# Swapping the weight split and the product sum at the head of each VectorE step

## The chip, the cores and the metric

One Trainium2 chip, eight cores, one program on all of them: each core takes 136 of the 1088 frames and reads all the weights itself. The metric is device microseconds of the slowest core. Engines: PE is TensorE (its weight loads are PEld), DVE is VectorE, ACT is ScalarE, POOL is GpSimd; SP issues every transfer.

## The reference

One layer of a streaming encoder in float32, D = 2048, E = 1024:

```python
h = rmsnorm(x, norm_g)
xa, za, v, bg, cg, zb, ga, gb = split(h @ w_in)          # 10240 columns
ya = (pool_mixer(xa) @ w_mix) * pool_scale * silu(za)    # trailing means over 2/4/8/16 frames
yb = bg * causal_conv3(cg * v) * silu(zb)
merged = sigmoid(ga + b) * (ya @ w_proj_pool) + sigmoid(gb + b) * (yb @ w_proj_conv)
y = rmsnorm(x + merged @ w_out, final_norm_g)
```

## The kernel before

Tokens lie along the free axis, channels on the 128 partitions. The weights come in units of 128 x 2048 float32 (1 MB, 128 output columns) and four small ones for the mix (0.25 MB), 114 through one loop and two in quarters at the start. A step makes two units (256 output columns). There are 60 steps: four groups of ZA, ZB, XA, CG, V, MIX, BG; then eight times GA, GB, AB; then eight times OUT.

To keep float32 accuracy, each unit passes through three engines. SP loads it into one of six `raw` buffers. ACT copies it to `hi` (four buffers, rounded). DVE subtracts, `lo = raw - hi` (four buffers, bf16): that is `weights_lo`, line 703. PE multiplies `hi` by the high and the rest part of the tokens (line 322), then `lo` by the tokens in bf16 (line 327). The two halves of a product stand beside each other in PSUM. ACT copies the second half out (`copy_low`, line 520, tile `low_sum`), and DVE adds them (`sum_product`, lines 713, 716 and 717), which raises `product_summed`.

All waits are on semaphores, written by hand, and each engine goes through its own list in order:

- SP (line 295) waits before the load of unit w until `lo` of unit w - 6 is made.
- ACT, in the pass after step s - 1: `copy_low` of step s - 1, `hi` of the first unit of step s + 2, its older operand work (`late`), the activation of step s - 1 (`post`), `hi` of the second unit of s + 2. For OUT, `post` stands ahead of both units. Units are so two steps ahead on ACT and one step ahead on DVE. `hi` of w waits for `lo` of w - 4.
- DVE, in iteration s: `post_1` of step s - 1 (the sum and, by kind, more: the window differences of XA, the gate products of AB, the residual of OUT), `weights_lo` of the first unit of step s + 1, `late` of step s - 2 (rest parts of operands such as `d_op`, `ya_op`, `yb_op`, `m_op`, line 725), `post_2` of s - 1, `weights_lo` of the second unit, `post_3`, and after V the taps. `weights_lo` of w waits for `hi` of w and for PE to have ended unit w - 4.
- PE runs the steps in order. It waits for `hi` and `lo` of each unit, for the operands of MIX, AB and OUT, and for a place in PSUM (four pairs of banks, free once the product four back is summed).

After the last AB the merge (line 763) and its rest part `m_op` (line 725) are in `post_1`, since OUT's first step needs them.

Of the kernel before, what the change touches and what calls it, by code (L numbers as in the profile page):

```python
# [57 lines left out]
def hybrid_stream_step(nc, x_t, consts_in, w_in, w_mix, w_proj, w_out, y_t, pool_tails_out, conv_tails_out):  # L58
# [49 lines left out]
    def units_done(kind, i):  # L108

        return UNITS_OF[STEP["AB" if kind in ("PA", "PB") else kind, i]][-1] + 1  # L110
# [16 lines left out]
    with ExitStack() as ctx:  # L127
# [6 lines left out]
        def f32(a):  # L134
            return a.bitcast(F32)
# [134 lines left out]
        def hi_count(n):  # L270

            return 2 * len(W_CHUNKS) + n - 1
# [423 lines left out]
        def _(dve):  # L696
            def weights_lo(w):
                cols = UNITS[w][1]
                dve.wait_ge(hi_made, hi_count(w))
                if w >= R_LO:  # L700

                    dve.wait_ge(unit_done, w - R_LO + 1)
                nc.vector.tensor_tensor(lo[:, w % R_LO, 0:cols], raw[:, w % R_RAW, 0:cols],  # L703
                                        f32(hi[:, w % R_HI, 0:cols]), ALU.subtract).then_inc(lo_made, 1)

            def sum_product(kind, i, dst, at_b=None):


                n, w = PRODUCT[kind, i], width(kind)
                high, low = ps[n % R_PS][:, :, 0:w], low_sum[:, n % 2, :, 0:w]  # L710
                dve.wait_ge(low_copied, n + 1)
                if at_b is None:
                    nc.vector.tensor_tensor(dst, high, low, ALU.add).then_inc(product_summed, 1)  # L713
                else:
                    n_a = w - SEG_B
                    nc.vector.tensor_tensor(dst[:, :, 0:n_a], high[:, :, 0:n_a], low[:, :, 0:n_a], ALU.add)  # L716
                    nc.vector.tensor_tensor(dst[:, :, at_b:at_b + SEG_B], high[:, :, n_a:w], low[:, :, n_a:w], ALU.add) \
                        .then_inc(product_summed, 1)

            def wait_sum(kind, i):  # L720
                dve.wait_ge(product_summed, PRODUCT[kind, i] + 1)
# [5 lines left out]
            def differences(i):  # L727

                window_steps = sum(k + 2 for k in range(i))

                a_end = xe[:, :, SEG_A:SEG_A + HALO]
                state = const("state_pool", 2 * i * HALO, 2 * HALO).rearrange("p (c n) -> p c n", c=2)
                nc.vector.scalar_tensor_tensor(xe[:, :, HALO + SEG_A:XE_B], a_end, const("keep"), state,
                                               ALU.mult, ALU.add).then_inc(xe_made, 1)
                dve.wait_ge(xe_made, i + 1)

                src = xe
                for k in range(i + 1):
                    half, m = 2 ** k, 2 ** (k + 1) - 1
                    dst = window[k % 2]  # L740
                    nc.vector.tensor_tensor(dst[:, :, m:XE_N], src[:, :, m:XE_N], src[:, :, m - half:XE_N - half],  # L741
                                            ALU.add).then_inc(window_step, 1)
                    window_steps += 1
                    dve.wait_ge(window_step, window_steps)
                    src = dst

                ratio = const("ratio", i * POOL_BUF, POOL_BUF).rearrange("p (c n) -> p c n", c=1)
                start = src[:, :, HALO:HALO + POOL_BUF]
                nc.vector.tensor_tensor(start, start, ratio.broadcast_to([P, 2, POOL_BUF]), ALU.mult) \
                    .then_inc(window_step, 1)  # L750
                dve.wait_ge(window_step, window_steps + 1)
                if i > 0:

                    dve.wait_ge(d_bf_made, i)
                for at, n, to in ((HALO, SEG_A, 0), (XE_B, SEG_B, SEG_A)):
                    d = nc.vector.scalar_tensor_tensor(diff[:, :, to:to + n], src[:, :, at:at + n], 1.0 / WINDOWS[i],
                                                       xe[:, :, at:at + n], ALU.mult, ALU.subtract)
                d.then_inc(diff_made, 1)

            def merge(i):  # L760

                dve.wait_ge(branch_gated, 2 * i + 2)
                nc.vector.tensor_tensor(branch[0][:, :, :], branch[0][:, :, :], branch[1][:, :, :], ALU.add) \
                    .then_inc(merged, 1)

            def merged_lo(i):
                operand_lo(m_op[:, 2 * i:2 * i + 2, :, :], branch[0][:, :, :], m_hi_made, i + 1, m_lo_made)

            def post_1(kind, i):

                c0 = 2 * i
                if kind == "XA":
                    if i > 0:

                        dve.wait_ge(pool_tails_copied, i)
                    sum_product(kind, i, xe, XE_B)
                    wait_sum(kind, i)
                    differences(i)
                if kind in ("ZA", "ZB"):
                    own = (za if kind == "ZA" else zb)[:, :, :]  # L780
                    sum_product(kind, i, own)
                    if i == 0:
                        r = rstd[:, HALO:TOK].rearrange("p (k n) -> p k n", k=1).broadcast_to([P, 2, MAIN])
                        wait_sum(kind, i)
                        nc.vector.tensor_tensor(own, own, r, ALU.mult).then_inc(early_scaled, 1)
                if kind == "CG":
                    sum_product(kind, i, cg[:, :, :])
                if kind == "MIX":
                    sum_product(kind, i, mixed[:, :, :])
                if kind == "V":  # L790
                    sum_product(kind, i, v[:, :, :])
                if kind == "BG":
                    if i > 0:

                        dve.wait_ge(yb_bf_made, i)
                    sum_product(kind, i, bg[:, :, :])
                if kind in ("GA", "GB"):
                    sum_product(kind, i, gate[("GA", "GB").index(kind)][:, :, :])
                if kind == "AB":
                    if i > 0:  # L800

                        dve.wait_ge(m_bf_made, i)
                    for b, name in enumerate(("PA", "PB")):
                        sum_product(name, i, branch[b][:, :, :])
                    for b, name in enumerate(("PA", "PB")):
                        wait_sum(name, i)
                        dve.wait_ge(gate_sigmoid[b], 2 * i + 2)
                        own = branch[b][:, :, :]
                        nc.vector.tensor_tensor(own, own, gate[b][:, :, :], ALU.mult).then_inc(branch_gated, 1)
                    if i == NJ - 1:  # L810
                        merge(i)
                        merged_lo(i)
                if kind == "OUT":
                    if i > 0:

                        dve.wait_ge(res_scaled, 2 * i)
                    n = PRODUCT[kind, i]
                    dve.wait_ge(unit_done, units_done(kind, i))
                    add_residual(res[:, :, :], ps[n % R_PS][:, :, 0:MAIN], ps[n % R_PS][:, :, MAIN:2 * MAIN],
                                 x[:, c0:c0 + 2, HALO:TOK], i + 1)  # L820
# [67 lines left out]
            def add_residual(dst, high, low, source, count):  # L888

                nc.vector.tensor_tensor(dst, low, source, ALU.add).then_inc(residual_added, 1)  # L890
                dve.wait_ge(residual_added, count)
                nc.vector.tensor_tensor(dst, high, dst, ALU.add).then_inc(product_summed, 1)
# [82 lines left out]
            for s in range(1, NS + 1):  # L975
                after = STEPS[s - 1]
                before = STEPS[s - 2] if s > 1 else None
                units = units_ahead(s, 1)
                if after == ("OUT", NJ - 1):
                    last_out()  # L980
                    break
                post_1(*after)
                for w in units[:1]:
                    weights_lo(w)
                if before:
                    late(*before)
                post_2(*after)
                for w in units[1:]:
                    weights_lo(w)
                post_3(*after)  # L990
                if before and before[0] == "V":
                    add_taps(before[1])
# [78 lines left out]
```

## Time and profile before

| | |
|---|---|
| median of 3 runs | 402.28 us (401.22 to 411.07) |
| span of the profiled execution, slowest core (core 7) | 396.8 us |
| spans of the eight cores | 382.9 to 396.8 us |
| busy in that span: PE, DVE, ACT | 357.4, 337.0, 294.2 us |
| busy share of the DMA engines, in 40 slices | 0.9 in nearly all |
| mean rate of the transfers | 307 GB/s |

The span runs from the first to the last instruction of a core; the runs' times also hold what lies around it, 5.5 us if the median is set against this span. The time of the profiled execution itself is not listed apart from its span. PE, DVE and the transfers are all nearly full over the whole span, so shares do not name the bound; it is read by stage. The start goes to about 33 us, the four groups from there to 203 us, the gates and branches (GA, GB, AB) to 338 us, the OUT steps to 387 us, and the rest is the last norm and the stores. In the timeline a row with xN joins N instructions, and what stands in brackets is how long the engine sat idle before it and what ended that.

### The profile page before, as it was taken

The page shows a single profiled execution, that of the slowest core. Times are in us where ns is not written, and L with a number is a line of the kernel's source. Part 1 is how long each engine was busy: PE and PEld are TensorE (multiplying, and loading weights), DVE is VectorE, ACT ScalarE, POOL GpSimd, SP SyncE. Part 2 cuts the span into 40 slices and gives each one's busy share as a digit, 9 for nine tenths or more (in the row PEclk, how much of TensorE's full clock was granted, in tenths as well). Part 3 has the DMA queues.
Part 4 walks back from the last instruction along what each step waited for, and adds up shares of the span by engine and source line. Part 5 has one row for each costly group of instructions (what it writes and reads, how often), then busy time and mean ns, then how long its engine had stood idle before and what let it go on. Part 6 is the DMA issues. An engine that isn't in the chain of part 4 may idle for free.

```text
span 396.8 us, 8590 instructions; the slowest of 8 cores (382.9 to 396.8 us)
## 1 busy us (share of the span) xinstructions
PE 357.4 (90%) x3644; PEld 347.3 (88%) x3644; DVE 337.0 (85%) x344; ACT 294.2 (74%) x363; POOL 6.0 (2%) x10
## 2 busy tenths in 40 slices
PE   3687899899989799979969999999999999899992
PEld 2586899899979699969969999999999999899991
DVE  2976898989897998979789889889788989999974
ACT  4689877876877777766887867887778777697840
POOL 4100000000000000000000000000000000000000
PEclk9989999999999999999989999999999999999997
DMA  7999699998999799979999999999999999999903
GB/s 179 279 341 343 230 320 327 341 338 297 296 330 335 282 302 326 332 255 301 328 341 334 351 344 341 343 344 312 329 344 342 334 346 342 343 339 295 347 0 114
DMA packets 20870, 121.70 MB, mean 307 GB/s; under 512 B 2400, under 2 KB 4704, under 8 KB 6752
## 3 DMA queue, kind: packets, MB, share of 16 engines
q1 hardware_dynamic: 20832, 121.15, 91.9%
q8 instruction: 29, 0.48, 0.5%
q14 instruction: 9, 0.07, 0.1%
HBM read 119.89 MB, written 1.25 MB: 305 GB/s over the span
## 4 chain that ended last, share of the span: by engine, by line
PE 36%; DMA 30%; DVE 19%; issue 8%; ACT 5%; SPq 1%; DVEq 0%; ACTq 0%
DMA raw<-w_in_dram 27%; PE ps L322 25%; DVE lo L703 13%; PE ps L327 11%; DMA raw<-w_out_dram 3%; ACT hi L506 2%; DVE window L741 1%; SPq L288 1%; ACT low_sum L520 1%; DVE h L1000 1%; SPq L284 0%; ACT m_op L525 0%; DVE bg L851 0%; ACT L546 0%; DVE xe L716 0%
## 5 line engine op out<-in xcount | busy, mean ns | idle before, releaser
L506 ACT ACTIVATE hi<-raw 128x2048 fp32r<-128x2048 f32 (+1 forms) x114 | 212.5, 1867 | 73.3 <-DMA raw<-w_in_dram 46.0
L703 DVE TENSOR_TENSOR lo<-raw,hi 128x2048 bf16<-128x2048 f32 (+1 forms) x114 | 252.3, 2227 | 2.1 <-ACT hi L506 2.1
L322 PE MATMUL ps<-x_op,hi 128*128 128x272 f32 (+2 forms) x1216 | 164.4, 292 | 1.4 <-ACT hi L506 1.3
L322 PEld LDWEIGHTS ps<-x_op,hi 128*128 128x128 f32 x1216 | 156.5, 188 | 1.8 <-DVE x_op L917 1.5
L327 PE MATMUL ps<-x_bf,lo 128*128 128x136 bf16 (+2 forms) x1216 | 81.7, 224 | 13.3 <-DVE lo L703 13.3
L327 PEld LDWEIGHTS ps<-x_bf,lo 128*128 128x128 bf16 x1216 | 72.7, 98 | 18.4 <-DVE lo L703 14.8
L322 PE MATMUL ps<-m_op,hi 128*128 128x272 f32 x320 | 44.4, 295 | 4.3 <-ACT hi L497 2.5
L322 PEld LDWEIGHTS ps<-m_op,hi 128*128 128x128 f32 x320 | 41.6, 192 | 5.0 <-issue 2.7
L327 PE MATMUL ps<-m_bf,lo 128*128 128x136 bf16 x320 | 22.6, 232 | 0.3 <-ACT m_bf L633 0.3
L322 PE MATMUL ps<-ya_op,hi 128*128 128x272 f32 x128 | 20.2, 302 | 2.5 <-DVE yb_op L725 2.5
L520 ACT ACTIVATE low_sum<-ps 128x272 f32<-128x272 f32 (+2 forms) x60 | 22.0, 380 | 0.0
L327 PEld LDWEIGHTS ps<-m_bf,lo 128*128 128x128 bf16 x320 | 20.4, 102 | 1.2 <-ACT m_bf L633 0.5
L322 PEld LDWEIGHTS ps<-ya_op,hi 128*128 128x128 f32 x128 | 17.8, 196 | 2.7 <-issue 2.7
L322 PE MATMUL ps<-yb_op,hi 128*128 128x272 f32 x128 | 19.3, 295 | 0.0
L322 PEld LDWEIGHTS ps<-yb_op,hi 128*128 128x128 f32 x128 | 17.9, 197 | 0.0
L713 DVE TENSOR_TENSOR za<-ps,low_sum 128x272 f32<-128x272 f32 x12 | 5.3, 440 | 10.6 <-ACT low_sum L520 10.6
L346 PE MATMUL ps<-lo,ones 128*128 128x152 f32 x16 | 5.2, 490 | 7.3 <-DVE lo L940 7.3
L346 PEld LDWEIGHTS ps<-lo,ones 128*128 128x128 f32 x16 | 4.0, 324 | 8.5 <-DVE lo L940 8.4
L327 PE MATMUL ps<-ya_bf,lo 128*128 128x136 bf16 x128 | 10.3, 223 | 0.1
L327 PE MATMUL ps<-yb_bf,lo 128*128 128x136 bf16 x128 | 10.2, 223 | 0.0
L940 DVE TENSOR_TENSOR lo<-lo 128x304 f32<-128x304 f32 x4 | 3.7, 920 | 7.3 <-ACT lo L622 7.3
L713 DVE TENSOR_TENSOR v<-ps,low_sum 128x272 f32<-128x272 f32 (+1 forms) x12 | 5.3, 441 | 5.4 <-ACT low_sum L520 5.3
(95 smaller groups left out, 200.1 us busy)
## 6 DMA issues: line engine op xcount, KB each, us to landing
raw<-w_in_dram SPq DMA_DIRECT2D x78, 1024.0 KB, 10.4
raw<-w_proj_dram SPq DMA_DIRECT2D x16, 1024.0 KB, 10.6
raw<-w_out_dram SPq DMA_DIRECT2D x16, 1024.0 KB, 10.6
raw<-w_in_dram SPq DMA_DIRECT2D x8, 256.0 KB, 8.1
x<-x_t_dram SPq DMA_DIRECT2D x4, 304.0 KB, 5.9
raw<-w_mix_dram SPq DMA_DIRECT2D x4, 256.0 KB, 8.1
y_t_dram<-h SPq DMA_DIRECT2D x2, 340.0 KB, 3.2
y_t_dram<-h SPq DMA_DIRECT2D x1, 272.0 KB, 2.5
```

The lines of the kernel that those rows point to most:

```text
L288: sp.dma_start(raw[:, w, cols], UNITS[w][0][:, cols]).then_inc(first_landed[w][k], 16)
L322: return nc.tensor.matmul(out[:, 0:2 * w].rearrange("p (h n) -> p h n", h=2), hi[:, n % R_HI, k * P:(k + 1) * P], op, start=first, stop=False)
L327: return nc.tensor.matmul(out[:, 0:op.shape[1]], lo[:, n % R_LO, k * P:(k + 1) * P], op, start=False, stop=last)
L346: m = nc.tensor.matmul(total, ones[:, :], x_square[:, c % R_SQUARE, k, :], start=False, stop=k0 + k == KD - n // 2 - 1)
L506: nc.scalar.activation(hi[:, w % R_HI, 0:cols], raw[:, w % R_RAW, 0:cols], ACT.Copy).then_inc(hi_made, 1)
L520: nc.scalar.activation(low_sum[:, n % 2, :, 0:w], ps[n % R_PS][:, :, w:2 * w], ACT.Copy) \
L703: nc.vector.tensor_tensor(lo[:, w % R_LO, 0:cols], raw[:, w % R_RAW, 0:cols], f32(hi[:, w % R_HI, 0:cols]), ALU.subtract).then_inc(lo_made, 1)
L713: nc.vector.tensor_tensor(dst, high, low, ALU.add).then_inc(product_summed, 1)
L741: nc.vector.tensor_tensor(dst[:, :, m:XE_N], src[:, :, m:XE_N], src[:, :, m - half:XE_N - half], ALU.add).then_inc(window_step, 1)
L940: nc.vector.tensor_tensor(own[:, 0:half, :], own[:, 0:half, :], own[:, half:2 * half, :], ALU.add) \
L1000: nc.vector.tensor_tensor(own, own, r, ALU.mult).then_inc(y_made, 1)
```

## The change

In the DVE loop the first unit's `weights_lo` moves from behind `post_1` to ahead of it. Nothing else changes: the same instructions, the same waits, the same buffers.

```diff
                 if after == ("OUT", NJ - 1):
                     last_out()
                     break
-                post_1(*after)
                 for w in units[:1]:
                     weights_lo(w)
+                post_1(*after)
                 if before:
                     late(*before)
                 post_2(*after)
```

## Rows read from the trace of the kernel before

**Rows 1.** First line of the page: the slowest core's span.
```profile
span 396.8 us, 8590 instructions; the slowest of 8 cores (382.9 to 396.8 us)
```

**Rows 2.** Waits, 37 to 204 us: who waited for whom; total us, times, longest.
```profile
PE ps L327 <- DVE lo L703: 12.4, 12, 1.8
...
DVE bg L713 <- ACT low_sum L520: 4.9, 4, 1.4
DVE xe L716 <- ACT low_sum L520: 4.7, 3, 1.9
DVE zb L713 <- ACT low_sum L520: 4.2, 4, 1.4
...
DVE za L713 <- ACT low_sum L520: 3.7, 2, 3.3
...
PE ps L322 <- DVE yb_op L725: 2.5, 1, 2.5
```

**Rows 3.** The same list, 204 to 397 us.
```profile
PE ps L322 <- DVE m_op L725: 1.5, 1, 1.5
...
PE ps L327 <- DVE lo L703: 0.9, 2, 0.6
```

**Rows 4.** Busy us by stretch: length, PE, PEld, DVE, ACT, POOL, clock, DMA share, GB/s.
```profile
203.18:337.60 134.42, 133.37 (x1408) 131.51 (x1409) 116.70 (x101) 104.69 (x118) 0.00 (x0) 0.99 0.99 339
37.00:203.18 166.18, 150.21 (x1549) 145.39 (x1548) 146.85 (x163) 126.25 (x163) 0.00 (x0) 1.00 0.94 310
```

**Rows 5.** Timeline of DVE around the third group's XA: start, us, instruction, idle before.
```profile
125.14 2.29 DVE L703 TENSOR_TENSOR lo<-raw,hi 128x2048 bf16<-128x2048 f32 x1
129.35 0.34 DVE L716 TENSOR_TENSOR xe<-ps,low_sum 128x176 f32<-128x176 f32 x1 [1.92 <-ACT low_sum L520]
...
132.47 4.48 DVE L703 TENSOR_TENSOR lo<-raw,hi 128x2048 bf16<-128x2048 f32 x2
```

**Rows 6.** Timeline of ACT there: the next V step's two high parts.
```profile
122.88 1.92 ACT L506 ACTIVATE hi<-raw 128x2048 fp32r<-128x2048 f32 x1 [0.32 <-DMA raw<-w_in_dram]
...
127.03 1.91 ACT L506 ACTIVATE hi<-raw 128x2048 fp32r<-128x2048 f32 x1 [1.92 <-DMA raw<-w_in_dram]
```

**Rows 7.** Timeline of PE there: the low products of that V step.
```profile
134.81 1.13 PE L327 MATMUL ps<-x_bf,lo 128*128 128x138 bf16 x16 [1.11 <-DVE lo L703]
137.01 1.13 PE L327 MATMUL ps<-x_bf,lo 128*128 128x138 bf16 x16 [1.07 <-DVE lo L703]
```

**Rows 8.** Timeline of ACT, DVE and PE in the first XA step.
```profile
31.68 1.89 ACT L506 ACTIVATE hi<-raw 128x2048 fp32r<-128x2048 f32 x1
...
36.58 0.44 DVE L713 TENSOR_TENSOR za<-ps,low_sum 128x272 f32<-128x272 f32 x1 [3.27 <-ACT low_sum L520]
...
39.84 1.21 PE L327 MATMUL ps<-x_bf,lo 128*128 128x152 bf16 x16 [1.09 <-DVE lo L703]
41.96 1.23 PE L327 MATMUL ps<-x_bf,lo 128*128 128x152 bf16 x16 [0.90 <-DVE lo L703]
```

**Rows 9.** Timeline of DVE after the second group's BG.
```profile
109.25 0.44 DVE L713 TENSOR_TENSOR bg<-ps,low_sum 128x272 f32<-128x272 f32 x1 [1.42 <-ACT low_sum L520]
...
112.56 0.44 DVE L725 TENSOR_TENSOR ya_op<-ya,ya_op 128x272 fp32r<-128x272 f32 x1 [0.67 <-ACT ya_op L525]
```

**Rows 10.** Timeline of DVE and PE between the last AB and OUT.
```profile
341.62 0.43 DVE L713 TENSOR_TENSOR za<-ps,low_sum 128x272 f32<-128x272 f32 x1
...
344.56 0.77 PE L322 MATMUL ps<-m_op,hi 128*128 128x272 f32 x4 [1.52 <-DVE m_op L725]
```

**Rows 11.** Timeline of DVE and ACT in an OUT step.
```profile
354.06 0.43 DVE L890 TENSOR_TENSOR ya<-ps,x 128x272 f32<-128x272 f32 x1
...
354.89 2.28 DVE L703 TENSOR_TENSOR lo<-raw,hi 128x2048 bf16<-128x2048 f32 x1
...
355.72 0.41 ACT L572 ACTIVATE zb<-ya 128x272 f32<-128x272 f32 x1
...
356.63 1.90 ACT L506 ACTIVATE hi<-raw 128x2048 fp32r<-128x2048 f32 x1
```

## The prediction

> **What bounds the kernel now.** I read the page first, then the waits by stage, then the busy time by stretch, then the timelines where PE waited. PE, DVE and the transfers are all close to full, so the question is in which stretch one of them stands still.
>
> The waits of the groups [rows 2] say that PE stood 12.4 us for a low part of the weights and 2.5 us for yb_op, while DVE, which makes both, stood 4.9 + 4.7 + 4.2 + 3.7 = 17.5 us before a sum, waiting for ACT's copy. After 204 us PE waited only 0.9 us for a low part and 1.5 us for m_op [rows 3]. So time is to be had in the groups, and about 3 us at most behind them.
>
> The stretches say the same of the transfers: in the groups the DMA engines were busy 0.94 of 166.18 us at 310 GB/s, in the gates and branches 0.99 at 339 GB/s [rows 4]. They stood idle 0.06 x 166.18 = 10.0 us in the groups, and then run full.
>
> How these hang together is seen at the third group's XA. DVE ended a low part at 125.14 + 2.29 = 127.43 and then stood 1.92 us in front of XA's sum [rows 5]. It waited for ACT's copy, and ACT had been held 1.92 us by a late weight landing until 127.03 [rows 6]. But the high part of the next unit was there: ACT made it at 122.88 + 1.92 = 124.80 [rows 6]. DVE could not start its low part, since the list puts the sum and its differences ahead: the two low parts began at 132.47 and ended at 136.95 [rows 5], and PE stood 1.11 and 1.07 us for them [rows 7]. Each late low part also delays the load of the unit six further on, and so the next high part.
>
> **What the change moves.** Nothing is added or removed. In 58 iterations one low part of 2.29 us (about 2.2 us of DVE's time, half of the 4.48 us pair) goes ahead of post_1. Two things follow: the low part may start before ACT's copy, and the sum comes later by 2.2 us less the idle time that is filled.
>
> Can the low part take over the wait? It waits for its high part and for PE's unit four back. By ACT's list the high part is made in the pass before the copy; by PE's order the unit four back is the first of the ended step or older, so it is done before the copy can begin. Outside OUT the moved wait therefore ends no later than the one it goes past. SP's queue keeps its order and is only released earlier; so is ACT's wait for a free high buffer.
>
> **The groups, directly.** First XA step: DVE stood 3.27 us, from 33.31 to 36.58, and the high part was ready at 31.68 + 1.89 = 33.57 [rows 8]. The first low part fits whole into that gap, the sum stays where it was, and the second comes 2.2 us earlier. PE's two waits there, 1.09 and 0.90 us [rows 8], go: I take -2.0.
>
> XA of the three later groups: the gap is shorter than 2.2 us, so the second low part comes earlier by just the gap. In the third group: low part 127.43 to 129.63, sum at 129.63 in place of 129.35, second low part done at 136.95 - 1.92 = 135.03. Over the three this is 4.7 us [rows 2], and PE's waits at the V steps shrink by about that. I take -4.7; the smallest of the three gaps had no PE wait right behind it, so it counts only through the loads that start sooner.
>
> BG iterations gain less directly. The low part goes into the gap of 1.42 us before the sum, but DVE then waits for ya_op, which ACT makes after a landed weight: it was held at 112.56 already [rows 9], and the second low part stands behind that. Those PE waits shorten only if weights land sooner. ZA and ZB have no such wait; their gaps are filled, and PE waited little there.
>
> Landings: the direct terms are 6.7 us and the idle DMA time 10.0 us, which leaves 3.3 us. About a third of it, 1.0 us, I give to the waits behind ya_op and to yb_op. The groups give -7.7. Bounds: PE waits nowhere for low parts or yb_op, -14.9, but the idle DMA time caps it at -10.0; if landings stay where they are, only the start is won, -2.0.
>
> The Trainium skill, "DMA: Bandwidth & Descriptors", in its section on the cost of a transfer, gives about 2 us plus the bytes at 436 GB/s; by it the engines at 339 GB/s [rows 4] would have a fifth to spare, the cap would not hold, and the groups could give -14.9. The trace shows share 0.99 at 339 GB/s, which speaks for the cap.
>
> **Who waits for the later sum.** ACT's activations, which ACT reaches only after copy and a high part of 1.92 us [rows 6]; the low part and the sum take DVE about 2.6 us, started up to 2 us earlier. Where ACT waits longer (the pool tails after XA) its next high part waits for a landing anyway; I cost it at nothing, and at up to 2.2 us in an iteration if the landing came first. PSUM places are needed four products later, so nothing is late there.
>
> **Gates and branches.** PE is full and the transfers are at 0.99 [rows 4]; gaps before sums are filled without gain. If the groups end earlier with no more weights in stock, the transfers' pace may show: their rate of 339 GB/s asks 2.097 MB / 339 = 6.19 us a step against PE's 133.37 / 22 = 6.06 in this stretch [rows 4], 0.13 x 22 = 2.8 us. I take +0.3, bounds 0 to +2.8.
>
> **Last AB to OUT: a loss.** Here post_1 also holds the gate products, the merge and m_op, and PE stands waiting for it. DVE began the sums at 341.62 [rows 10], straight after a low part, with no gap. Now the first low part of the second OUT step, needed only some 10 us later, stands in front: +2.2 less the gap that an earlier iteration fills, 0.36 us by the timeline. PE goes on at 346.4 instead of 344.56 [rows 10]. OUT is bound by PE from there, so +1.85 goes to the end.
>
> **OUT.** A new loop: ACT's square waits for the residual sum, that for a low part, that for a high part, and the next high part stands behind the square on ACT. One turn is 1.92 (high part) + 2.28 (low part) + 0.83 (residual sum, 354.06 to 354.89) + 0.91 (ACT, 355.72 to 356.63) [rows 6, 11] and about 0.2 of hand-overs: 6.1 us against PE's 6.0 a step. High parts are about 3 us early, so over six steps this stays hidden; with no such stock it costs 0.9. I take +0.2 for the last sums.
>
> **Sum.** -2.0 - 4.7 - 1.0 + 0.3 + 1.85 + 0.2 = -5.35. The span goes from 396.8 [rows 1] to 391.4, and with the 5.5 us that the median holds beyond this span the time to 396.9 us, against 402.28. A measurement tells about 2%, 8 us; this is inside it.
>
> **Rivals.**
>
> 1. *Transfers set the pace already.* Low parts start earlier, loads queue sooner and land when they did. For it: 1.00 - 0.94 is little, and the chain at 127.03 begins with a landing [rows 6]. Against: in the same stretch the engines do stand idle. Only the start is won: -2.0 + 1.85 + 0.3 + 0.2 = +0.35, some 401 to 404 us.
> 2. *The knot of the groups comes loose.* All 14.9 us of PE waits [rows 2] go, by more stock or by transfers that catch up faster than 339 GB/s: -14.9 + 2.35 = 389.7; with the cap of 10.0, 394.6. For it: one core ran 382.9 us [rows 1], so such a pace exists.
> 3. *Slower: the delayed residual sum ties ACT and DVE in OUT.* Without early high parts PE pays 0.1 us a step and the late sum itself 2.2 us at the end, and the groups give nothing: 402.28 + 1.85 + 0.9 + 2.2 = 407.2. It decides once high parts in OUT come less than a turn ahead, that is when PE shows waits for hi there. It speaks against it that ACT is two steps ahead. It does not reach 410.3.
> 4. *No effect:* the moved low part waits for its high part as long as the sum waited. Rows 6 and 8 show the high part there 2 to 3 us sooner, so I give this next to nothing.
>
> **How the numbers follow.** Forecast, 394.5 to 399.5: 0.50. Rival 1: 0.24. Rival 2: 0.18, from 389.7 to 394.6; most of this and a little of the forecast's low end lie below 394.2. Rival 3: 0.08, nearly all within 2%. The range from 392.0 to 403.5 leaves out about 0.2 of these. Faster by over 2%: 0.20; within: 0.76; slower: 0.04.
>
> **What would show it.** Right: DVE's waits before sums nearly gone, replaced by low parts; PE's waits for lo in the groups down from 12.4 to about 5; DMA share in the groups at 0.97 or more; PE's wait for m_op up from 1.5 to about 3.4. Rival 1: ACT's waits for landings as long as before and PE's waits moved, not gone. Rival 3: waits of PE for hi or of ACT for the residual in OUT. I would be wrong if the later sums hold ACT in the groups, so that ya_op and the high parts come later than the loads allow.

## The result and the profile after

The changed kernel takes 395.15 us (median of 4 runs, 393.12 to 396.34) against 401.75 us for the kernel before: ratio 0.986, 95% interval 0.982 to 0.990, or 5.6 us less, which is clear of the noise and inside 2%. The medians lie 6.6 us apart, but the ratio leaves out one run of the kernel before (411.07 us) that fell in a slower state of the chip. Predicted were 396.9 us and a gain of 5.35 us. The profiled span of the slowest core, now core 4, is 392.2 us where that of core 7 was 396.8 [rows 1].

The waits of the changed kernel from 37 to 204 us (who waited for whom, total us, times, longest) answer to [rows 2]:

```profile
ACT hi L506 <- DMA raw<-w_in_dram: 24.3, 32, 1.7
ACT pool_tails L539 <- DVE xe L733: 4.3, 4, 1.4
DVE ya_op L725 <- ACT ya_op L525: 3.4, 4, 1.0
...
PE ps L322 <- DVE yb_op L725: 2.6, 1, 2.6
PE ps L322 <- DVE d_op L725: 2.4, 4, 1.2
DVE d_op L725 <- ACT d_op L525: 2.1, 3, 1.0
...
DVE yb_op L725 <- ACT yb_op L525: 1.3, 2, 0.9
DVE zb L713 <- ACT low_sum L520: 0.9, 1, 0.9
PE ps L327 <- DVE lo L703: 0.7, 2, 0.6
DVE xe L716 <- ACT low_sum L520: 0.6, 1, 0.6
```

DVE's 17.5 us in front of sums are down to 1.5, and PE's 12.4 us for low parts to 0.7. The wait for yb_op is unchanged, and the one for d_op has grown from 1.0 to 2.4 us. Part of DVE's idle time has moved: before the operands ya_op, d_op and yb_op it now stands 3.4 + 2.1 + 1.3 = 6.8 us, where it stood 2.4 us before ya_op alone. ACT still waits 24.3 us for landings; the kernel before has 28.9 there:

```profile
ACT hi L506 <- DMA raw<-w_in_dram: 28.9, 27, 2.2
```

Busy us by stretch (length, PE, PEld, DVE, ACT, POOL, clock, DMA share, GB/s) answers to [rows 4]; the third row is the stretch behind PE's return at OUT:

```profile
37.00:203.18 166.18, 160.31 (x1645) 156.79 (x1645) 155.49 (x172) 135.94 (x174) 0.00 (x0) 0.99 1.00 334
203.18:337.60 134.42, 128.58 (x1378) 126.54 (x1378) 114.58 (x100) 99.54 (x114) 0.00 (x0) 0.99 1.00 337
337.00:341.00 4.00, 4.00 (x19) 3.88 (x20) 2.41 (x2) 4.00 (x3) 0.00 (x0) 0.50 0.98 324
```

The DMA engines now have no idle time: 1.00 at 334 GB/s where the groups showed 0.94 at 310. The same clock times hold later work now, since the first AB begins at 192.31 us instead of 203.18.

DVE around the third group's XA (start, us, instruction, idle before) answers to [rows 5]:

```profile
120.04 4.48 DVE L703 TENSOR_TENSOR lo<-raw,hi 128x2048 bf16<-128x2048 f32 x2
124.44 0.33 DVE L716 TENSOR_TENSOR xe<-ps,low_sum 128x176 f32<-128x176 f32 x1
...
127.12 0.51 DVE L756 SCALAR_TENSOR_TENSOR diff<-window,xe 128x144 f32<-128x144 f32 x2
127.55 2.89 DVE L703 TENSOR_TENSOR lo<-raw,hi 128x2048 bf16<-128x2048 f32 x2
```

Two low parts now run back to back ahead of XA's sum, which no longer waits: the idle 1.92 us have been filled. Behind 204 us, the waits that answer to [rows 3]:

```profile
ACT zb L572 <- DVE ya L892: 10.4, 6, 2.9
...
PE ps L322 <- DVE m_op L725: 3.4, 1, 3.4
...
PE ps L327 <- DVE lo L703: 2.4, 3, 1.5
```

PE and DVE from the first AB to OUT, with the step that answers to [rows 10]:

```profile
192.31 1.85 PE L322 MATMUL ps<-ya_op,hi 128*128 128x272 f32 x8 [2.57 <-DVE yb_op L725]
...
334.01 0.43 DVE L713 TENSOR_TENSOR za<-ps,low_sum 128x272 f32<-128x272 f32 x1
...
336.96 1.27 PE L322 MATMUL ps<-m_op,hi 128*128 128x272 f32 x4 [3.42 <-DVE m_op L725]
338.04 0.68 PE L327 MATMUL ps<-m_bf,lo 128*128 128x136 bf16 x4
338.47 6.22 PE L322 MATMUL ps<-m_op,hi 128*128 128x272 f32 x32
344.52 2.07 PE L327 MATMUL ps<-m_bf,lo 128*128 128x136 bf16 x32
346.40 4.26 PE L322 MATMUL ps<-m_op,hi 128*128 128x272 f32 x32
```

PE resumes OUT at 336.96 instead of 344.56 [rows 10], but after 3.42 us of standing instead of 1.52. The next 32 high products, the second OUT step, take 6.22 us, while those of the step after it take 4.26 us: the granted clock is 0.50 from 337 to 341 us (the third row of stretches). That is 1.2 of 2.4 GHz, where PE had been at full speed before the wait (1.00 from 330 to 333 us). In the kernel before, the products behind the wait ran at full speed:

```profile
345.18 0.41 PE L327 MATMUL ps<-m_bf,lo 128*128 128x136 bf16 x4
345.40 4.24 PE L322 MATMUL ps<-m_op,hi 128*128 128x272 f32 x32
```

Marks of the slowest core in the two profiles, before and after: first AB 203.18 and 192.31, so -10.9 us; from there to PE's return at OUT 141.38 and 144.65, +3.3 (1.9 of it m_op's wait, 1.5 waits for low parts); from there to the end 52.24 and 55.24, +3.0 (1.27 + 0.68 + 6.22 against 0.77 + 0.41 + 4.24 is 2.75 of it). The sum is -4.6, the difference of the spans. The cores did not gain alike: their first AB began at 190.3 to 203.2 us before and begins at 190.7 to 194.0 now, so the late cores gained and the quickest, core 5, did not (190.3 to 191.2).

### The profile page after: what moved, and what is told of

Same layout as the page of the kernel before. It is cut to its first block, busy times and chain, and to the rows that moved or that the text cites. A ratio compares the mean times of both kernels' runs of the same rounds, so it can differ in the third digit from the quotient of the medians.

```text
span 392.2 us, 8589 instructions; the slowest of 8 cores (387.5 to 392.2 us)
## 1 busy us (share of the span) xinstructions
PE 358.1 (91%) x3644; PEld 349.3 (89%) x3644; DVE 337.2 (86%) x344; ACT 294.3 (75%) x363; POOL 6.0 (2%) x10
## 4 chain that ended last, share of the span: by engine, by line
DMA 39%; DVE 23%; PE 21%; issue 10%; ACT 4%; SPq 2%; DVEq 0%; ACTq 0%
DMA raw<-w_in_dram 36%; DVE lo L703 17%; PE ps L322 15%; PE ps L327 6%; DMA raw<-w_out_dram 3%; SPq L288 2%; ACT hi L506 2%; DVE window L741 1%; ACT m_op L525 1%; DVE x_op L917 1%; DVE h L1000 1%; ACT x_bf L668 0%; SPq L284 0%; DVE v L713 0%; ACT d_op L525 0%
## 5 line engine op out<-in xcount | busy, mean ns | idle before, releaser
L327 PE MATMUL ps<-x_bf,lo 128*128 128x136 bf16 (+2 forms) x1216 | 80.5, 224 | 0.9 <-DVE lo L703 0.7
L322 PE MATMUL ps<-m_op,hi 128*128 128x272 f32 x320 | 48.1, 310 | 7.2 <-DVE m_op L725 3.4
L322 PEld LDWEIGHTS ps<-m_op,hi 128*128 128x128 f32 x320 | 45.2, 207 | 8.0 <-DVE m_op L725 3.6
L327 PE MATMUL ps<-m_bf,lo 128*128 128x136 bf16 x320 | 21.3, 224 | 0.3 <-ACT m_bf L633 0.3
L327 PEld LDWEIGHTS ps<-m_bf,lo 128*128 128x128 bf16 x320 | 19.1, 99 | 1.3 <-ACT m_bf L633 0.5
L725 DVE TENSOR_TENSOR m_op<-za,m_op 128x272 fp32r<-128x272 f32 x8 | 3.5, 442 | 16.8 <-ACT m_op L525 16.8
L327 PEld LDWEIGHTS ps<-ya_bf,lo 128*128 128x128 bf16 x128 | 7.7, 98 | 3.4 <-DVE lo L703 3.0
L572 ACT ACTIVATE zb<-ya 128x272 f32<-128x272 f32 x6 | 2.6, 431 | 10.4 <-DVE ya L892 10.4
```

The source lines that it names most:

```text
L322: return nc.tensor.matmul(out[:, 0:2 * w].rearrange("p (h n) -> p h n", h=2), hi[:, n % R_HI, k * P:(k + 1) * P], op, start=first, stop=False)
L327: return nc.tensor.matmul(out[:, 0:op.shape[1]], lo[:, n % R_LO, k * P:(k + 1) * P], op, start=False, stop=last)
L725: nc.vector.tensor_tensor(op[:, :, 1, :], source, f32(op[:, :, 0, :]), ALU.subtract).then_inc(done, 1)
```

## The experiments

Theory: the gain comes from the groups, above all where XA's sum held back two low parts, and something is given back behind the last AB. The rivals are a gain in OUT or the gates, a loss that is only the wait, and transfers that would have set the pace anyway. All edits are to the changed kernel. The order is switched per iteration by one condition:

```diff
+                low_first = CONDITION
+                if not low_first:
+                    post_1(*after)
                 for w in units[:1]:
                     weights_lo(w)
-                post_1(*after)
+                if low_first:
+                    post_1(*after)
```

**The change again.** No edit.

> The changed kernel once more, on the chip of the other three, so that they can be set against it. Both theories: about 0.986 of before.

Measured: 0.994 (0.991 to 0.997), 2.5 us less; this interval and that of the first measurement do not meet. In these runs cores 2 and 3, in one of them all four cores of their die, were granted a mean clock of 0.954 to 0.971 and took 392 to 397 us, against 0.976 to 0.985 and 389 to 394 us on the other die. In the profile of core 3 an OUT step shows it, 4.73 us for 32 high products where the first measurement has 4.26:

```profile
357.87 4.73 PE L322 MATMUL ps<-m_op,hi 128*128 128x272 f32 x32
```

Why the clock was lower there stays open. On the other die the slowest core took 392.2 us on the mean, and 398.0 with the kernel before on the same chip: 0.985. So the first measurement, 0.986, is the one used here.

**Only the groups, and only the rest.**

```diff
+                low_first = s <= STEP["BG", NG - 1] + 1    # groups
+                low_first = s > STEP["BG", NG - 1] + 1     # rest
```

> The new order in the four groups, the old order from the first gate step on. If the whole gain lies in the groups: as fast as the changed kernel with the last AB kept, 10 to 12 us under before. If the gates gain too: 1 us or more slower than that.

> The old order in the groups, the new order from the first gate step on. Theory A: the gates and branches gain nothing, the last AB and the clock cost what they cost in the changed kernel, so 3 to 5 us over before. Rival (filled gaps gain in the gates too): within 1.5 us of before. Theory of the late residual sum in OUT: more than 6 us over before, with PE waiting for high parts in OUT.

Measured: groups 0.977 (0.974 to 0.981), 9.2 us less; rest 1.008 (1.005 to 1.012), 3.3 us more. The gain is all in the groups, and the rest costs. Nothing is won in OUT or the gates.

**Old order after the last AB alone**, run on two chips.

```diff
+                low_first = after != ("AB", NJ - 1)
```

> The change everywhere but after the last AB, where the sums, the merge and m_op stay ahead of the low part. Theory A (the moved low part makes PE wait longer for m_op, and the longer wait also brings PE's clock down): PE's wait for m_op falls from 3.4 us to 1.2 to 1.7 us, the granted clock stays at 1.0 through the first OUT steps, and the time is 4 to 5 us under the changed kernel. Theory B (only the wait counts; the slow OUT start has another cause): 1.5 to 2 us under it, clock still down. Theory C (OUT is bound by transfers): no difference.

> The change with the last AB kept, once more, for comparison with the other three on one chip: 0.975 to 0.978 of before.

Measured: 0.976 (0.972 to 0.980) and 0.977 (0.972 to 0.982). This beats both kernels: 391.4 us in the first. Its PE timeline:

```profile
335.94 0.77 PE L322 MATMUL ps<-m_op,hi 128*128 128x272 f32 x4 [1.20 <-DVE m_op L725]
...
336.77 4.24 PE L322 MATMUL ps<-m_op,hi 128*128 128x272 f32 x32
```

With 1.20 us of standing, the high products behind it take 4.24 us. One iteration out of 58 gives back all that the rest lost: the version is as fast, against the kernel before, as the groups alone.

**The wait filled.** Sixteen unused products into a free PSUM bank while PE would stand for m_op; the order is that of the change.

```diff
+    if k0 > 0:
+        wait_place("OUT", 1)
+        for k in range(16):
+            fill = ...    # the next step's place in PSUM
+            nc.tensor.matmul(fill, hi[...], m_op[...], start=True, stop=True)
```

> The changed kernel with 16 matmuls more on PE ahead of its wait for m_op; they write to a PSUM bank that the next step starts anew, and their products are not used. The wait for m_op ends at the same time. Theory A: PE stands only some 1.4 us, its clock stays at 1.0, the first OUT step takes 4.1 us in place of 6.2 us, and the time is 2.5 to 3 us under the changed kernel. Theory B: no difference, or slower by what the matmuls take.

Measured: 0.981 (0.976 to 0.985). Its timeline and the stretch behind:

```profile
335.04 2.25 PE L438 MATMUL ps<-m_op,hi 128*128 128x272 f32 x16
338.65 0.77 PE L322 MATMUL ps<-m_op,hi 128*128 128x272 f32 x4 [1.36 <-DVE m_op L731]
...
339.48 4.24 PE L322 MATMUL ps<-m_op,hi 128*128 128x272 f32 x32
```
```profile
339.00:343.00 4.00, 4.00 (x36) 3.94 (x35) 2.72 (x2) 4.00 (x3) 0.00 (x0) 1.00 0.98 344
```

m_op comes as late as in the changed kernel, 3.6 us after PE ran out of work, but PE worked for 2.25 us of it and the clock stayed at 1.00. So wait and clock are two costs. From the change (0.986, another chip) to the filled wait (0.981) are 2.1 us; from there to the old order after the last AB (0.976, same chip) 1.9 us. The intervals of the ratios overlap; the eight cores' profiles separate the two. From PE's return at OUT to the end of the span the cores take 53.9 to 55.2 us in the changed kernel, 52.9 to 53.4 with the wait filled and 53.0 to 53.6 with the old order after the last AB: the clock costs 1.2 us on the mean, about 2 on the slowest core. From the first AB to that return they take 143.9 to 146.4 us with the wait filled and 141.0 to 142.7 with the old order: that is the wait.

**Parts of the groups.** XA and the first iteration; XA alone; the groups without either; the groups without BG.

```diff
+                low_first = after[0] == "XA" or s == 1
+                low_first = after[0] == "XA"
+                low_first = 1 < s <= STEP["BG", NG - 1] + 1 and after[0] != "XA"
+                low_first = s <= STEP["BG", NG - 1] + 1 and after[0] != "BG"
```

> The new order only in the iterations after XA (four) and after the first ZA. My terms for these two places were 2.0 and 4.7 us and they meet no loss at the end, so by them 6 to 7 us under before. Rival (the loads that every filled gap starts sooner count as much): 3 to 5 us under before, and the other group iterations give the rest.

> The new order only after the four XA steps, the start left as it was. By my terms 4.7 us under before and 2.0 us slower than with the start. Rival (the start's gain is absorbed by transfers that land when they did): as fast as with the start, 6 to 7 us under before.

> The complement: the new order in all other group iterations, the old one after XA, after the first ZA and from the gates on. By my terms (only 1.0 us for all of these): 1 to 2 us under before, and PE still waits at the V steps. Rival (loads started sooner count as much): 4 to 7 us under before.

> The new order in the groups, but the old order after BG. If a low part moved there only waits longer for ya_op afterwards (my step): the same as with the whole groups, 9 to 10 us under before. If the earlier load counts: 2 to 3 us slower than that.

Measured: XA and start 0.984 (0.980 to 0.988); XA alone 0.983 (0.979 to 0.986), 6.9 us; the groups without either 1.000 (0.997 to 1.003); without BG 0.977 (0.974 to 0.980), as fast as whole. So four iterations of 58 bring most, BG nothing, and the others (start, ZA, ZB, CG, V, MIX) some 2.3 to 2.9 us, but nothing in the run that leaves out XA. That run leaves out the first iteration as well; since the first iteration adds nothing to XA, I take XA to be what the others need. The run with XA and start shows how the start's gain is lost; DVE, then PE:

```profile
37.25 2.28 DVE L703 TENSOR_TENSOR lo<-raw,hi 128x2048 bf16<-128x2048 f32 x1
42.63 0.44 DVE L713 TENSOR_TENSOR zb<-ps,low_sum 128x272 f32<-128x272 f32 x1 [3.10 <-ACT low_sum L520]
```
```profile
45.80 1.13 PE L327 MATMUL ps<-x_bf,lo 128*128 128x138 bf16 x16 [0.57 <-DVE lo L703]
48.01 1.13 PE L327 MATMUL ps<-x_bf,lo 128*128 128x138 bf16 x16 [1.07 <-DVE lo L703]
```

The time won ahead of ZA's sum is stood off ahead of ZB's, where the old order still holds, and PE waits at CG. In the groups without XA and the first iteration, PE's waits stay where they were, as at the V step of the fourth group (1.76 and 1.07 us in the kernel before):

```profile
175.48 1.13 PE L327 MATMUL ps<-x_bf,lo 128*128 128x138 bf16 x16 [0.96 <-DVE lo L703]
177.68 1.13 PE L327 MATMUL ps<-x_bf,lo 128*128 128x138 bf16 x16 [1.07 <-DVE lo L703]
```

DVE's waits in that run, 37 to 204 us, show where the time won goes:

```profile
DVE ya_op L725 <- ACT ya_op L525: 7.1, 4, 2.4
DVE xe L716 <- ACT low_sum L520: 7.1, 4, 2.3
```

In the kernel before they were 2.4 us and 4.7 us (the second in [rows 2]). Ahead of XA's sums all eight cores stand longer than before, 6.3 to 7.9 us against 3.3 to 5.3.

**Half the bytes.** Old order after the last AB, and from the first GA to the last AB only half the columns of each unit are loaded, so that part of the products is made from stale weights.

```diff
+    if UNITS_OF[STEP["GA", 0]][0] <= w < UNITS_OF[STEP["OUT", 0]][0]:
+        cols, source = cols // 2, source[:, 0:cols // 2]
...
```

> The change with the last AB kept, and of each weight unit from the first gate step to the last AB only half the columns are loaded, so the products there are made with stale halves; this part of the computation is left out. If the transfers set the pace in the gates and branches: PE's waits for low parts there go, and the time falls by 2 to 4 us against the kernel with the last AB kept. If DVE's or ACT's order sets it: no difference.

Measured: 0.958 (0.954 to 0.962), 7.6 us less than the groups alone on the same chip, and more than expected. The stretch of the groups alone, then that of half the bytes:

```profile
190.00:335.00 145.00, 139.06 (x1464) 136.73 (x1464) 125.07 (x111) 109.79 (x128) 0.00 (x0) 0.99 1.00 337
```
```profile
190.00:335.00 145.00, 143.63 (x1538) 142.16 (x1539) 132.39 (x117) 115.34 (x133) 0.00 (x0) 1.00 0.71 208
```

With the engines busy 0.71 PE loses its waits for low parts and for m_op and is busy 143.63 of 145 us. On all eight cores only the wait for yb_op, 1.6 us, is left to PE from 185 to 335 us, and the profile lists no wait of ACT for a landing there. So once the groups are quick, the transfers hold the gates and branches.

**yb_op earlier.** Old order after the last AB, and the rest part of BG's last operand goes ahead of the weights on ACT and DVE, to take away PE's wait at the first AB.

```diff
+                yb_first = before == ("BG", NG - 1)
+                if yb_first:
+                    late(*before)
...
```

> The last AB kept, and in the pass after the first GA the operand yb_op goes ahead of the weights on ACT and DVE, so that PE does not stand 2.3 us at the first AB. If PE's wait and the clock that falls behind it count at the end: 2 to 3.5 us under the kernel with the last AB kept. If the transfers set the pace of the gates and branches: the time comes back as waits for low parts further on, and less than 1 us is won.

Measured: 0.977 (0.974 to 0.980), nothing won over the 0.977 without it. PE's waits from 186 us on, and its first AB:

```profile
PE ps L327 <- DVE lo L706: 7.6, 7, 1.9
PE ps L322 <- DVE yb_op L728: 0.4, 1, 0.4
```
```profile
190.69 1.24 PE L322 MATMUL ps<-ya_op,hi 128*128 128x272 f32 x8 [0.37 <-DVE yb_op L728]
...
328.49 0.65 PE L327 MATMUL ps<-ya_bf,lo 128*128 128x136 bf16 x8 [1.86 <-DVE lo L706]
```

Without the edit, on the same chip:

```profile
PE ps L327 <- DVE lo L703: 3.0, 4, 1.3
PE ps L322 <- DVE yb_op L725: 2.9, 1, 2.9
```

The wait for yb_op is gone, 2.5 us, and comes back as 4.6 us of waits for low parts.

## Why the prediction was right, and where its steps missed

The forecast of a small gain inside 2%, won in the groups and partly lost behind the last AB, was right. That the sum came out within 0.3 us was luck: two errors stand against each other, as the groups gave 9.2 us where 7.7 was forecast, and the end cost more than was forecast.

- *Where the gain comes from.* Right in place, 1.5 us too small in size: groups -9.2 us, the rest not faster. XA was named as the main knot, and it is (-6.9 us alone).
- *Start, "I take -2.0".* The mechanism was read rightly (the first low part is at 34.77, ahead of the sum, and PE waits for no low part in the XA and CG steps behind it), but the term was not its own: with XA alone or with both, the time is the same within the intervals. The trace above shows it stood off ahead of ZB's sum.
- *XA, "I take -4.7".* Mis-sized: -6.9. The gaps themselves sum to 4.7 [rows 2]. I argue that the loads that start sooner are the rest; no run here parts the two.
- *BG, ZA, ZB and yb, -1.0.* That BG gains little was right: without it the groups are as fast. The others, the start among them, gave 2.3 to 2.9 with XA free and nothing without XA and the start, so these terms do not add. yb_op kept its wait, 2.5 before and 2.6 after.
- *The cap of 10.0 us by idle DMA time.* Held only nearly: with the engines at 1.00 the first AB of the slowest core is 10.9 us earlier in these two profiles (10.5 with core 7 in both); by the runs the groups gave 9.2. PE's waits for low parts fell from 12.4 to 0.7 us, and not to the 5 that were forecast, so the groups came nearer to rival 2 with the cap than to the forecast's -7.7. Rival 2's faster transfers did not come: the rate at share 1.00 is 334 to 337 GB/s. The Trainium skill, "HBM Reference", section "Specifications (TRN2)", gives about 358 GB/s per core when both cores of a pair stream; the rows lie 6 to 7% under it, with eight cores streaming.
- *Rival 1.* Wrong for the groups (ACT's landing waits fell by 4.6 us, and PE's waits for low parts went) but right for what follows them once the groups are quick: half the bytes gave 7.6 us, and the earlier yb_op nothing.
- *The later sums.* Taken at nothing; they cost little, but not nothing: ACT's wait at the pool tails rose from 2.7 to 4.3 us, and PE's for d_op from 1.0 to 2.4.
- *Gates and branches, +0.3.* Under-sized: waits for low parts there rose from 0.9 to 2.4 us, +1.5, inside the stated 2.8.
- *Last AB to OUT, "+1.85 goes to the end".* The wait is right to 0.1 us: 1.52 to 3.42. What failed is that the step stopped at the wait: PE then ran at half clock, and the same products took 2.75 us longer on the slowest core. The end cost about 3.3 us (the rest alone) to 4.0 us (change against the old order after the last AB) and not 2.35.
- *OUT.* Right: the new loop turns in 6.18 us against PE's 5.97 (346.40 to 352.37), and PE never waits behind m_op. One of rival 3's two signs came, ACT standing for the residual (10.4 us, 3.6 before), but not its price. Two of the residual sums, one turn apart:

```profile
349.01 0.43 DVE L890 TENSOR_TENSOR ya<-ps,x 128x272 f32<-128x272 f32 x1
...
355.19 0.43 DVE L890 TENSOR_TENSOR ya<-ps,x 128x272 f32<-128x272 f32 x1
```

Why the gaps outside XA are worth time only with XA free, the run without XA shows in part: DVE stands longer ahead of XA's sums and of ya_op, and PE's waits at the V steps stay. How much of the time won goes each way was not tried by itself. Open stay the part of XA's 6.9 us beyond its own gaps, and the lower clock of one die when the change was measured again.

## What to carry to other kernels

An engine that goes through its list in order should have ready work standing ahead of a wait, if what stands behind the wait is not urgent; look for the few places where a wait holds back work that the bound engine needs (four iterations brought 6.9 of 9.2 us here), and keep the old order where the waiting instruction is itself what that engine stands for. Price a longer stand of PE as wait plus clock. In a stretch whose transfers are full, a wait taken away can come back as other waits, as the one for yb_op did here; what helped there was fewer bytes.

## What the runs showed of the hardware

PE's clock after a wait was not expected. After standing 3.40 to 3.42 us for m_op all eight cores of the changed kernel fell to the low clock (a mean of 0.91 from 325 to 345 us on seven cores and 0.83 on the slowest). Of the cores that stood as long when the change was measured again and in the rest alone, 13 of 15 did. In the first run of the old order after the last AB and in the run with the wait filled, after 1.2 to 1.4 us, none did. In the run of the groups alone two of eight did, both after 1.81 us, and a third core that stood as long kept its clock. So the length of the stand alone does not decide. The kernel before already has it at its first AB, where PE of the slowest core stood 2.55 us (its stretch behind):

```profile
203.20:207.00 3.80, 3.80 (x18) 3.80 (x19) 2.02 (x2) 3.66 (x5) 0.00 (x0) 0.55 0.98 347
```

The Trainium skill, "TensorE: Matmul & The Clock Gate", section "HAM oscillation — how this bites in real kernels", describes a kernel in which the wait for data between bursts lets the clock fall, so that each next burst starts at the low clock. These rows agree in kind (0.50, and 0.55 over a stretch in which the clock rises again), though not every core fell. Filling the wait with unused products kept the clock at 1.00. A low clock need not cost time: at the first AB the earlier yb_op kept the clock up (8 products in 1.24 us, against 1.85 in the changed kernel) and the time did not change; by the run with half the bytes the transfers set the pace there.
